# Plain f32 matmuls with the weights as loaded, in place of three matmuls with split weights, for a mixer's own-position projections

## What was changed

The q heads, the projections gv, gu, go, ga, gb and yb no longer split their weights: 56 slots have neither a `w_hi` copy on ScalarE nor a `w_lo` subtraction on GpSimd. TensorE multiplies the raw f32 slot as soon as it has landed by f32 activations, one plain f32 matmul for one product. For the projections that is a new tile `xn`, the last 131 positions of `h` scaled by the norm's weights (8 small ScalarE copies); q is computed for those 131 positions and not for the last 256. `sgh` and `sgl` become one f32 tile `sgf`, without VectorE's subtraction. While the plain slots are being loaded the 3 `w_hi` and 3 `w_lo` buffers serve as raw buffers too, which makes a ring of 9; a raw buffer of a plain slot is free when TensorE has used it. GpSimd's loads of `w_s` and the rows move behind its last subtraction. Some semaphores are merged; order and number of the pieces in the delta rule's gaps stay.

```diff
+RAW_MID = (0, 1, 2, 11, 12, 13, 14, 15, 16)
+PLAIN = ("q", "gv", "gu", "go", "ga", "gb", "yb")
...
+        raws += [tile(f"w_raw{len(raws) + j}", [P, DT * P], f32, SPLIT_AT + 4 * KB * j) for j in range(2 * SPLIT_RING)]
+        split_home = {0: (11, 14), 1: (12, 15), 2: (13, 16), 3: (17,)}
...
         def raw_buffer(n):
-            return n % RAW_RING if n < first_tail else RAW_TAIL[(n - first_tail) % len(RAW_TAIL)]
+            if n < first_plain:
+                return n % RAW_RING
+            return RAW_MID[(n - first_plain) % len(RAW_MID)] if n < first_tail else RAW_TAIL[(n - first_tail) % len(RAW_TAIL)]
...
-            return plan.kts[n][0].kind in ("k", "ab", "v", "q", "yb") + PROJ
+            return plan.kts[n][0].kind in ("k", "ab", "v")
...
+        def released(use):
+            n, role = use
+            return slot_used(n) if role == "split" or plain(n) else lo_done(n)
...
                 if before is not None:
-                    sp.wait_ge(*lo_done(before))
+                    sp.wait_ge(*released(before))
...
                     n = done[0]
-                    w, (b, before), r = slot_width(n), split_of[n], raw_of[n][0]
+                    done[0] += 1
+                    if plain(n):
+                        continue
+                    w, b, r = slot_width(n), split_of[n], raw_of[n]
                     act.wait_ge(w_loaded[r], 16 * raw_fills[n])
-                    if before is not None:
-                        act.wait_ge(*slot_used(before))
+                    for use in split_after[n]:
+                        act.wait_ge(*released(use))
                     A(his[b][:, 0:w], raws[r][:, 0:w], ACT.Copy).then_inc(w_hi_done, 1)
...
+                        if p:
+                            for k in range(DT):
+                                A(xn[:, k, 0:XN], h[:, k, HALF - XN:HALF], ACT.Copy, scale=vecs[:, V_NM + k:V_NM + k + 1])\
+                                    .then_inc(pr["xn"], 1)
...
+            def query(u):
+                n = u.slots[0]
+                w = raws[raw_of[n]][:, :].rearrange("p (k m) -> p k m", m=P)
+                pe.wait_ge(w_loaded[raw_of[n]], 16 * raw_fills[n])
+                bank_free(u)
+                for k in range(DT):
+                    if u.i == 0:
+                        pe.wait_ge(pr["xn"], k + 1)
+                    last = MM(acc[u.u % NACC][:, 0:XN], w[:, k, :], xn[:, k, 0:XN], start=(k == 0), stop=(k == DT - 1))
+                last.then_inc(acc_done, 1)
+
+            def plain_positions(u, s, a, ready=None):
+                n = u.slots[s]
+                w = raws[raw_of[n]][:, :].rearrange("p (k m) -> p k m", k=KPS)
+                pe.wait_ge(w_loaded[raw_of[n]], 16 * raw_fills[n])
+                if s == 0:
+                    bank_free(u)
+                for j in range(KPS):
+                    k = s * KPS + j
+                    if ready is not None:
+                        pe.wait_ge(*ready(k))
+                    end = s == len(u.slots) - 1 and j == KPS - 1
+                    last = MM(acc[u.u % NACC][:, :], a(k), w[:, j, :], start=k == 0, stop=end)
+                last.then_inc(acc_done if s == len(u.slots) - 1 else w_used, 1)
...
-                    positions(u, s, lambda k: xh[:, k, own_at], lambda k: xl[:, k, own_at])
+                    plain_positions(u, s, lambda k: xn[:, k, TAPS - 1:XN])
                 elif u.kind == "q":
-                    features(u, xh, xl)
+                    query(u)
...
-                    positions(u, s, lambda k: sgh[:, k, :], lambda k: sgl[:, k, :],
-                              ready=(lambda k: [(pr["sgl"], k // HG + 1)]) if u.i == 0 else None)
+                    plain_positions(u, s, lambda k: sgf[:, k, :],
+                                    ready=(lambda k: (pr["sgf"], k // HG + 1)) if u.i == 0 else None)
```

More of the change, by code:

```diff
@@ L197, in build @@
         raws = [new(f"w_raw{s}", [P, DT * P]) for s in range(RAW_RING)]
+        SPLIT_AT = here[0]
         his = [new(f"w_hi{s}", [P, DT * P], f32r) for s in range(SPLIT_RING)]
@@ L210, in build, with plain @@
         los += [tail_tile(f"w_lo{s}", f32r) for s in range(SPLIT_RING, SPLIT_RING_E)]
+        raws += [tile(f"w_raw{len(raws) + j}", [P, DT * P], f32, SPLIT_AT + 4 * KB * j) for j in range(2 * SPLIT_RING)]
+        split_home = {0: (11, 14), 1: (12, 15), 2: (13, 16), 3: (17,)}
+        def plain(n):
+            return plan.kts[n][0].kind in PLAIN
+        first_plain = min(n for n in range(len(plan.kts)) if plain(n))
         def raw_buffer(n):
-            return n % RAW_RING if n < first_tail else RAW_TAIL[(n - first_tail) % len(RAW_TAIL)]
+            if n < first_plain:
+                return n % RAW_RING
+            return RAW_MID[(n - first_plain) % len(RAW_MID)] if n < first_tail else RAW_TAIL[(n - first_tail) % len(RAW_TAIL)]
         def split_buffer(n):
             return n % SPLIT_RING if n < first_tail else (n - first_tail + SPLIT_RING) % SPLIT_RING_E
[L218 to L222, removed]
+        raw_of, split_of, raw_fills, raw_after, split_after = [], [], [], [], []
+        seen, user = {}, {}
         for n in range(len(plan.kts)):
-            raw_of.append(ring(n, raw_buffer))
-            split_of.append(ring(n, split_buffer))
-            b = raw_of[n][0]
+            b = raw_buffer(n)
+            raw_of.append(b)
             seen[b] = seen.get(b, 0) + 1
             raw_fills.append(seen[b])
+            raw_after.append(user.get(b))
+            user[b] = n, "raw"
+            split_of.append(None if plain(n) else split_buffer(n))
+            split_after.append([])
+            if not plain(n):
+                for home in split_home[split_of[n]]:
+                    if home in user and user[home] not in split_after[n]:
+                        split_after[n].append(user[home])
+                    user[home] = n, "split"
         GATE_AT = here[0]
@@ L259, in build @@
         feat = [P, DT, OWN]
-        sgh, sgl = tile("sgh", feat, f32r, H_AT + 12 * KB), tile("sgl", feat, f32r, HH_AT + 4 * KB)
+        sgf = tile("sgf", feat, f32, H_AT + 12 * KB)
+        XN = OWN + TAPS - 1
+        xn = tile("xn", [P, DT, XN + 1], f32, GATE_AT + 4 * HALF + 64)
+        q_sq = [tile(f"q_sq{b}", [P, BLK], f32, HL_AT + 8 * KB + 4 * BLK * b) for b in range(NB)]
         fw = tile("fw", own, f32, H_AT)
@@ L282, in sem @@
             return ctx.enter_context(nc.semaphore(name))
-        w_loaded = [sem(f"w_loaded{s}") for s in range(len(RAW_TAIL))]
+        w_loaded = [sem(f"w_loaded{s}") for s in range(len(raws))]
         w_hi_done, w_ready, w_ready_pool, w_used, acc_done = sem("w_hi_done"), sem("w_ready"), sem("w_ready_pool"), sem("w_used"), sem("acc_done")
@@ L299, in build @@
             "S")}
-        pr = {n: sem(f"proj_{n}") for n in ("act", "hT", "bn", "var", "root", "inv", "z", "zw", "zs", "w_st", "gd",
-                                            "mix_read", "sg", "sgh", "sgl", "yb")}
+        rows_sq, rows_stat, rows_root = sem("rows_sq"), sem("rows_stat"), sem("rows_root")
+        pr = {n: sem(f"proj_{n}") for n in ("act", "hT", "ln", "root", "zw", "zs", "w_st", "gd",
+                                            "mix_read", "sg", "sgf", "xn", "yb")}
         tl = {n: sem(f"tail_{n}") for n in (
-            "o_sq", "o_var", "o_root", "o_inv", "o_n", "on", "oT", "oh", "ol", "ya", "m", "mT", "mh", "ml", "h2", "n2_sq",
-            "n2_var", "n2_root", "n2_inv", "h2T", "x2h", "x2l", "silu", "hid", "hidT", "hh", "hl", "h3", "nf_sq",
-            "nf_sum", "nf_root", "nf_inv", "out")}
+            "o_sq", "o_var", "o_root", "o_inv", "o_n", "on", "oT", "oh", "ol", "ya", "m", "mT", "mh", "ml", "h2",
+            "h2T", "x2h", "x2l", "silu", "hid", "hidT", "hh", "hl", "h3", "out")}
         conv_index = {}
@@ L382, in by_pool, with hi_done @@
         def by_pool(n):
-            return plan.kts[n][0].kind in ("k", "ab", "v", "q", "yb") + PROJ
+            return plan.kts[n][0].kind in ("k", "ab", "v")
         def lo_done(n):
-            return w_ready_pool if by_pool(n) else w_ready, sum(by_pool(m) == by_pool(n) for m in range(n + 1))
+            return w_ready_pool if by_pool(n) else w_ready, sum(by_pool(m) == by_pool(n) for m in range(n + 1) if not plain(m))
+        def hi_done(n):
+            return w_hi_done, sum(not plain(m) for m in range(n + 1))
+        def released(use):
+            n, role = use
+            return slot_used(n) if role == "split" or plain(n) else lo_done(n)
         def slot_used(n):
@@ L450, in _ @@
             for n in range(2, len(plan.kts)):
-                b, before = raw_of[n]
+                b, before = raw_of[n], raw_after[n]
                 if before is not None:
-                    sp.wait_ge(*lo_done(before))
+                    sp.wait_ge(*released(before))
                 if n >= first_tail and b >= RAW_RING and before is None:
@@ L462, in _ @@
                         sp.wait_ge(pr["yb"], NB)
-                    else:
```

(62 more changed lines are left out.)

15 lines of the change are left out of this document (6 added, 9 removed).

## The computation

```python
h = h + 0.5 * swiglu_ffn(rmsnorm(h, ffn1_norm_w), ...)       # first FFN, all positions
h = h + hybrid_mixer(h, ...)
h = h + 0.5 * swiglu_ffn(rmsnorm(h, ffn2_norm_w), ...)       # second FFN, own positions
return rmsnorm(h, final_norm_w)

def hybrid_mixer(h, ...):
    n = rmsnorm(h, norm_w)
    qkv, g_out, b_raw, a_raw, gm_u, gm_v, gate_a, gate_b = jnp.split(n @ w_in, points, axis=-1)
    q, k, v = split(silu(causal_depthwise_conv(qkv, conv_w)))   # q and k then l2-normalized
    o = gated_delta_rule_chunked(q, k, v, beta, log_alpha)
    y_a = (rmsnorm(o, dn_norm_w) * silu(g_out)) @ dn_w_o
    y_b = spatial_gating(gelu(gm_u), gelu(gm_v), ...) @ gm_w_o
    merged = sigmoid(gate_a) * y_a + sigmoid(gate_b) * y_b
    return merged @ w_out
```

## Baseline

| | us |
|---|---|
| time, median of 3 runs | 1493.41 (1490.99 to 1496.19) |
| the profiled execution | 1497.13, span of its slowest core 1495.0 |
| spans of the 8 cores | 1473.0 to 1495.0, granted clock 0.955 to 0.972 |
| PE busy | 1382.1 (92%) |
| DVE busy | 800.7 (54%) |
| ACT busy | 652.6 (44%), of it L530, the `w_hi` copies, 320.2 in 308 |
| POOL busy | 240.9 (16%), of it L503, its `w_lo`, 212.6 in 90 |

### Its profile

One profiled execution on the slowest core, in us unless ns is written; L12 is line 12 of the kernel. 1 busy time (PEld: TensorE's weight loads), 2 busy tenths in 40 slices (PEclk: granted clock), 3 DMA queues, 4 the chain that ended last, 5 costly groups with the idle time before them and its releaser, 6 DMA issues.

```text
span 1495.0 us, 25771 instructions; the slowest of 8 cores (1473.0 to 1495.0 us)
## 1 busy us (share of the span) xinstructions
PE 1382.1 (92%) x10938; PEld 1126.3 (75%) x10938; DVE 800.7 (54%) x1269; ACT 652.6 (44%) x982; POOL 240.9 (16%) x134
## 2 busy tenths in 40 slices
PE   4999999999999899999999999999779868987997
PEld 3888888888787777887887887777668556765786
DVE  4443444345676843444453355568735263417897
ACT  5232232123476524314422422546434655555786
POOL 1000000000573000000000000134123574640000
PEclk9999999999999999999999999999979787988999
DMA  4433333332522232232222221222113343439896
GB/s 140 115 97 96 99 99 99 99 91 79 162 71 85 73 84 71 71 85 72 71 86 72 72 77 54 83 77 85 57 46 126 114 156 112 144 115 301 288 328 236
DMA packets 47345, 167.76 MB, mean 112 GB/s; under 512 B 5280, under 2 KB 5424, under 8 KB 47232
## 3 DMA queue, kind: packets, MB, share of 16 engines
q1 hardware_dynamic: 45648, 161.04, 35.3%
q0 software_dynamic: 1296, 4.56, 1.1%
q10 hardware_dynamic: 288, 0.52, 0.1%
HBM read 165.58 MB, written 0.52 MB: 111 GB/s over the span
## 4 chain that ended last, share of the span: by engine, by line
PE 81%; DVE 8%; ACT 6%; issue 2%; DMA 1%; POOL 1%; POOLq 0%; SPq 0%; DVEq 0%; ACTq 0%
PE acc L1249 21%; PE acc L1250 20%; PE acc L1251 20%; PE acc L1269 4%; PE acc L1271 3%; PE acc L1270 3%; ACT w_hi L530 2%; PE aux L1406 2%; DVE dn_TTc L1007 1%; DVE w_lo L813 1%; PE aux L1396 1%; PE aux L1448 1%; ACT dn_TT L650 1%; PE aux L1356 1%; PE aux L1299 1%
## 5 line engine op out<-in xcount | busy, mean ns | idle before, releaser
L530 ACT ACTIVATE w_hi<-w_raw 128x1024 fp32r<-128x1024 f32 (+2 forms) x308 | 320.2, 1045 | 655.5 <-PE acc L1251 569.1
L1249 PE MATMUL acc<-xh,w_hi 128*128 128x512 f32 (+2 forms) x1040 | 415.9, 400 | 25.6 <-DVE w_lo L813 13.1
L1250 PE MATMUL acc<-xl,w_hi 128*128 128x512 f32 (+2 forms) x1040 | 404.1, 389 | 0.0
L1251 PE MATMUL acc<-xh,w_lo 128*128 128x512 f32 (+2 forms) x1040 | 403.8, 388 | 0.0
L503 POOL TENSOR_TENSOR w_lo<-w_raw,w_hi 128x1024 fp32r<-128x1024 f32 (+1 forms) x90 | 212.6, 2370 | 1102.9 <-ACT w_hi L530 1102.6
L813 DVE TENSOR_TENSOR w_lo<-w_raw,w_hi 128x1024 fp32r<-128x1024 f32 (+1 forms) x218 | 259.0, 1201 | 67.7 <-ACT w_hi L530 66.5
L1249 PEld LDWEIGHTS acc<-xh,w_hi 128*128 128x128 f32 (+1 forms) x1040 | 198.9, 191 | 72.3 <-issue 19.1
L1250 PEld LDWEIGHTS acc<-xl,w_hi 128*128 128x128 f32 (+1 forms) x1040 | 199.0, 191 | 40.1 <-issue 2.8
L1251 PEld LDWEIGHTS acc<-xh,w_lo 128*128 128x128 f32 (+1 forms) x1040 | 198.6, 191 | 40.6
L1249 PE MATMUL acc<-hh,w_hi 128*128 128x512 f32 x352 | 140.8, 400 | 0.0
L1250 PE MATMUL acc<-hl,w_hi 128*128 128x512 f32 x352 | 138.6, 394 | 0.0
(11 more groups left out here) (287 smaller groups left out, 1696.8 us busy)
## 6 DMA issues: line engine op xcount, KB each, us to landing
w_raw<-in_w_gate SPq DMA_DIRECT2D x44, 512.0 KB, 3.9
w_raw<-in_w_up SPq DMA_DIRECT2D x44, 512.0 KB, 3.9
w_raw<-in_w_gu SPq DMA_DIRECT2D x44, 512.0 KB, 8.3
w_raw<-in_w_mix SPq DMA_DIRECT2D x40, 512.0 KB, 3.8
w_raw<-in_w_down SPq DMA_DIRECT2D x32, 512.0 KB, 4.1
w_raw<-in_w_dn SPq DMA_DIRECT2D x22, 512.0 KB, 12.3
w_raw<-in_w_k SPq DMA_DIRECT2D x16, 512.0 KB, 3.9
w_raw<-in_w_v SPq DMA_DIRECT2D x16, 512.0 KB, 3.8
```

The source lines that it names most:

```text
L530: A(his[b][:, 0:w], raws[r][:, 0:w], ACT.Copy).then_inc(w_hi_done, 1)
L1249: MM(o, hi[:, k, :], a[:, k, part], start=(k == 0), stop=False)
L1250: MM(o, hi[:, k, :], z_[:, k, part], start=False, stop=False)
L1251: last = MM(o, lo[:, k, :], a[:, k, part], start=False, stop=(k == kt - 1))
```

## A guess before measuring

It took PE's own work to bound most of the second delta rule, with 33 of 200 us in gaps; +11 - 20 - 5 made 14 us less, 1480 us, range 1462 to 1503.

## On the chip

The kernel now needs 1.4% less time.

The changed kernel takes 1469.99 us (median), the kernel before 1492.2 us over the same comparison: a ratio of 0.9856, 95% interval 0.9836 to 0.9877, so about 21.5 us less. Some executions run with a lower granted clock on one die (four of the eight cores) and are longer whatever the kernel (here one of the changed kernel's four, 1496.33 us); the ratios leave them out.

What follows compares the result with a forecast made beforehand.

Steps and rivals of the forecast that it cites:

- TensorE's work: Second delta rule, q, projections and yb: plain f32 matmuls make about 11 us more PE work at the 0.87 clock.
- gaps closed by a relieved ScalarE: Second delta rule: without ScalarE's weight splits, 17 to 25 of PE's 33 us of gaps go, summed as -20.
- earlier weight loads: Tail, where DMA is nearly full: nine buffers ahead bring loading forward about 4 slots of 1.6 us, some 5 us.
- GpSimd is not waited for much: Second delta rule: removing 56 GpSimd subtractions of about 2.4 us was given no term of its own in the sum.
- the sign of it: Second delta rule: PE waits 10.4 us for one ScalarE copy of the delta rule, behind ScalarE's weight splits.
- the price of a 512-column product: On PE: about 0.7 us as a split product, about 0.85 us as plain f32 without the last drain.
- For q it put a product at 0.27 us: q: a product falls from 3 x 0.12 to some 0.27 us, 64 times, 6 us less.
- the 16 us more for the 96 products: 80 products of the projections and 16 of yb gain 0.17 us each on PE, 16 us more.
- The rival named for the other side: Second delta rule: VectorE's and PE's round-trip gaps stay, PE carries 11 us more: 1503 us; slower by over 0.3%: 0.21.

## Afterwards

### Why the prediction was right in its direction, its range and near its size, and wrong in its reason

The prediction said 1480 us, 14 us less, from three terms: TensorE's work +11, gaps closed by a relieved ScalarE -20, earlier weight loads -5. The measured change was about -21.5 us (ratio 0.9856, 0.9836 to 0.9877). The main cause is one it dismissed with "GpSimd is not waited for much", and priced at nothing. That the sum still came near is luck: a term of -20 that was worth nothing stands where one of -16 to -23 was left out, and +11 and -5 were each wrong by several us.

- **The main cause: GpSimd's 56 subtractions, mostly because they held up VectorE.** With the three matmuls kept and only the subtractions gone, the kernel took 0.9889 of the time before, 16.5 us less. Three runs with one plain matmul for a product, on weights that ScalarE still copied, show the way it works: with the subtractions kept and waited for, 1.0001; with them gone, 0.9846; with GpSimd subtracting two unrelated SBUF tiles for nobody, 0.997. So about 18 of 23 us come from GpSimd working beside VectorE. The remaining 5, by waiting for its result, hardly stand out of the noise, and with three matmuls the division was not tested. What suffers is VectorE's masking instruction with two SBUF inputs (32x128), at the head of the delta rule's chain. In the kernel before it took up to 2,441 ns instead of 281, and six of the eight in one chunk were long: 14.2 us for the eight instead of 2.4, before a step for which PE then waited 7.1 us. With GpSimd subtracting for nobody the way from this chunk's masking to the next chunk's was 13 us longer than with GpSimd idle. With GpSimd doing memsets, which read nothing, the masking took 281 ns. The Trainium skill's page "SBUF — State Buffer", section "SBUF: two separate sides", states that VectorE and GpSimd share one pair of SBUF ports as an exclusive lock for a whole instruction, and that a VectorE instruction with two SBUF inputs takes part only against a GpSimd instruction that reads SBUF. By that rule the masking slows beside a subtraction and not beside a memset, and it is held up by no more than one GpSimd instruction at a time; the traces agree on each (a mean of 880 ns over 24 beside subtractions, 281 beside memsets, and maskings of 2.34 to 2.44 us beside subtractions of about 2.4).
- **ScalarE's relief (-20): wrong.** The prediction took ScalarE's weight copies, and their wait for a free buffer, to be what holds TensorE up. The wait was real, 29.6 us on ScalarE for PE, but it cost nothing that these runs could find. With plain matmuls, no subtraction, and all 56 copies made and waiting 31.7 us for PE, the kernel took 0.9846 of the time before; with six copy buffers and no such wait 0.9868; without any copy (the changed kernel) 0.9856. PE's own wait for ScalarE's `dn_V` copy, a step of the delta rule that I gave as the sign of it, was 10.4 us before, 9.4 with the subtractions gone and the whole gain there, and 7.0 with GpSimd busy and most of the gain lost. I added up a wait of an engine off the path and took the gaps of PE, which do shrink from 33 to 18 us of 200, to be its doing. Whether the wait costs anything beside running subtractions was not tested.
- **TensorE's work (+11): the price of a 512-column product was right, the term was mis-sized.** A plain product of 512 columns took 0.86 us as read, against 0.69 for three matmuls (the prediction's rounded 0.85 and 0.7 would give 0.15, not 0.17, and 14 us). For q it put a product at 0.27 us; sixteen records, eight products, took 1.95 us, 0.22 each without the drain of the last, so 9 us less and not 6. And the 16 us more for the 96 products are not all paid: with the subtractions in both, the projections' stage grew by 9 us and q's shrank by 5, and with none in either it grew by 3 and q's shrank by 7. In sum the form was worth nothing beside the subtraction (1.0001) and a gain of 6 us (0.9889 to 0.9846, intervals just touching) without it. The likely reason, that longer fill covers gaps that PE has anyway, is argued from the 18 us idle left and was not tested by itself.
- **Earlier loads of the tail's weights (-5): not there.** From the first copy after the delta rule to the output the traces read 135.8 us before and 135.1 after. With three raw buffers in place of nine the changed kernel took 0.9894, its projections' stage 190.0 us instead of 181.0 and its tail 135.3: what the nine buffers give, at most some 6 us, is ahead of the tail. With three raw buffers TensorE waited 0.6 to 4.0 us a core for weight DMA ahead of the tail, with nine not at all. Probably the nine make up for the `w_hi` buffers that a slot no longer passes through: with three raw and three copy buffers it was 0.9846.
- **The rival named for the other side** (gaps are VectorE's and PE's own round trips and stay, 1503 us) had the right engines. The gaps that went were in large part in that chain (PE's waits for `dn_Tc` and `dn_Xc` of 7.1 and 7.4 us fell to 0 and 1.9), and they went because the chain got shorter.

What a better reading would have used: one row, L1007, in two windows of the same trace. The masking instruction took 282 ns on average in the first delta rule, where GpSimd is quiet, and 821 in the second, where it is not, with 24 instructions of one shape in each; its longest, 2,441 ns, is as long as a GpSimd subtraction. And in PE's waits, 7.1 us for `dn_Tc` and 7.4 for `dn_Xc`, both VectorE's, stood together above the 10.4 that I chose. GpSimd, which I set aside, was busy 107 of the 200 us.

### What to carry to other kernels

An engine that is hardly waited for can still set the time: before writing off its work as hidden, compare the mean duration of the other engines' instructions, same shape, where it is busy and where it is idle. VectorE instructions with two SBUF inputs on a critical chain and GpSimd instructions that read SBUF do not belong side by side: here 0.28 us became 2.4. Look at the longest as well as at the mean, as a few long ones in one place can hide in it. And a large wait on an in-order queue is worth what its removal gives, which a second set of buffers tests cheaply; here 32 us of it were worth nothing.

### What the runs showed of the hardware that was not expected

- A VectorE instruction's recorded duration includes the time for which GpSimd holds it up: the trace shows no wait, only a longer busy bar (2.38 us for 32x128, against 0.28). DVE's busy time fell from 800.7 to 777.5 us for that reason in the main: 15.1 us in the masking and 6.4 in three other groups with two SBUF inputs, against 1.2 us for the two subtractions that the change removes.
- A memset on GpSimd left the two-input masking at 281 ns, but one VectorE instruction with a single SBUF tensor input, `z<-gv` of 128x1024, took 2.15 to 2.17 us on all 8 cores of that run, against 0.81 in the others:

```profile
L1116 DVE TENSOR_SCALAR z<-gv,st 128x1024 f32<-128x1024 f32 x1 | 2.1, 2150 | 0.0
```

  The same page of the Trainium skill, "SBUF — State Buffer", section "SBUF: two separate sides", counts VectorE instructions in a two-port mode among those that take the shared pair, against any GpSimd instruction. The row fits that, if this instruction runs in such a mode, which no run here shows by itself. A hint is that it takes 812 ns for 1,024 elements when undisturbed, and another `TENSOR_SCALAR`, on `conv_late`, 755 ns for 512.
- The granted clock in the window of the second delta rule was 0.87 before and 0.92 after on the slowest cores, with PE idle 33 and 18 us of 200, so part of the gain is clock that came with the closed gaps. Between the maskings of two chunks, with GpSimd subtracting for nobody and with it idle, the same 824 matmuls kept PE busy for 61.5 us at 0.86 and for 57.2 us at 0.97: about 4 of the 14 us that this stretch of that core lost. For the changed kernel against the one before the two were not separated.
